# A streaming encoder step: row groups of the query projection reordered, bisections of tiles 1 to 7 rehosted, the sample's A batches dealt among its last B batches

**Profile.** How to read it: one execution, slowest core, us unless ns; L and a number is a source line. 1 busy time by engine, 2 the same in 40 slices (tenths; PEclk the granted TensorE clock), 3 DMA queues, 4 the chain that set the end, 5 groups by cost and what they waited for, 6 DMA issues and landing times. The chain is left out here.

```text
span 3735.2 us, 50774 instructions
## 1 busy us (share of the span) xinstructions
PE 3428.3 (92%) x19481; PEld 2927.8 (78%) x19481; DVE 2078.3 (56%) x3631; ACT 1911.4 (51%) x3105; POOL 254.8 (7%) x450
## 2 busy tenths in 40 slices
PE   8997998656899799999999789999998999999998
PEld 6886877335788688877888688888887888799997
DVE  4334566795565677677666555555554433543334
ACT  2223574774565587776775355565553333332232
POOL 0000001000011100011000100110001000100000
PEclk9998999876999999999999899999999999999999
DMA  5557444853631323343332721111113322421211
GB/s 164 155 143 236 144 134 134 295 183 98 162 78 52 141 91 118 123 147 117 106 110 85 237 54 45 48 46 41 24 63 129 108 91 90 135 91 68 91 68 51
DMA packets 236323, 419.52 MB, mean 112 GB/s; under 512 B 33120, under 2 KB 134112, under 8 KB 227136
## 3 DMA queue, kind: packets, MB, share of 16 engines
q1 hardware_dynamic: 196192, 338.38, 28.4%
q0 software_dynamic: 15712, 66.83, 5.4%
q10 hardware_dynamic: 24192, 11.24, 1.4%
HBM read 335.69 MB, written 80.12 MB: 111 GB/s over the span
## 5 line engine op out<-in xcount | busy, mean ns | idle before, releaser
L1413 PE MATMUL rPV<-rV,rPTr 128*128 128x64 f32 (+1 forms) x2592 | 337.6, 272 | 1.9 <-ACT rPTr L1481 1.9
L1413 PEld LDWEIGHTS rPV<-rV,rPTr 128*128 128x128 f32 x2592 | 327.4, 192 | 11.0 <-DVE rO L1570 1.8
L1481 ACT ACTIVATE rPTr<-rTP 128x512 f32<-128x512 f32 (+1 forms) x360 | 189.5, 553 | 269.9 <-PE rTP L1402 267.5
L2672 ACT ACTIVATE gRU<-rLG 128x512 f32<-128x512 f32 (+1 forms) x64 | 41.7, 652 | 498.0 <-PE rLG L2489 498.0
L2489 PE MATMUL rLG<-gA_hi,gW_hi 128*128 128x320 f32 (+2 forms) x784 | 223.0, 334 | 7.9 <-DVE gW_lo L2711 6.1
L2489 PE MATMUL rLG<-gA_hi,gW_lo 128*128 128x320 f32 (+2 forms) x784 | 222.5, 334 | 0.0
L1465 ACT ACTIVATE rX<-rX,rmx 128x1168 f32<-128x1168 f32 (+7 forms) x128 | 210.1, 1642 | 24.2 <-DVE rmx L1533 24.2
L2489 PE MATMUL rLG<-gA_lo,gW_hi 128*128 128x320 f32 (+2 forms) x784 | 222.5, 333 | 0.0
L2489 PE MATMUL pLG<-fA_hi,fW_hi 128*128 128x512 f32 (+1 forms) x544 | 208.3, 383 | 14.7 <-DVE fW_lo L2711 11.0
L1007 ACT ACTIVATE fajunk<-faS,fav 128x2064 int8<-128x2064 f32 (+4 forms) x120 | 205.4, 1712 | 11.7 <-DMA y<-fY 9.4
L2489 PE MATMUL pLG<-fA_hi,fW_lo 128*128 128x512 f32 (+1 forms) x544 | 207.6, 382 | 0.0
(11 more groups left out here) (474 smaller groups left out, 8814.8 us busy)
## 6 DMA issues: line engine op xcount, KB each, us to landing
fW_raw<-w_up SPq DMA_DIRECT2D x32, 1024.0 KB, 5.1
fW_raw<-w_down SPq DMA_DIRECT2D x32, 1024.0 KB, 5.0
gW_raw<-w_up SPq DMA_DIRECT2D x32, 1024.0 KB, 5.1
gW_raw<-w_down SPq DMA_DIRECT2D x32, 1024.0 KB, 4.9
qT<-qOUT SPq DMA_DIRECT2D x40, 512.0 KB, 3.3
sKB<-cache_kb SPq DMA_DIRECT2D x8, 2048.0 KB, 11.1
sVB<-cache_vb SPq DMA_DIRECT2D x8, 2048.0 KB, 11.4
kT<-ktz ACTq DMA_DIRECT2D x17, 640.0 KB, 4.8
```

The lines of the kernel that those rows point to most:

```text
L1413: mm = pe.matmul(pv[:, 0:size], PTr[n % 3][:, j - 4 * k, :], V[:, j, a:a + size], start=(j == 0), stop=(j == blk[t] - 1))
L1481: act.activation(PTr[n % 3][:, 0:size, :], TP[bank_use[("p", n)] % 2][:, 0:size, :], ACT.Copy).then_inc(s_pt, 1)
L2672: act.activation(RU[:, 0:nt * P].rearrange("p (n w) -> p n w", n=n), UP[f % 2][:, 0:n, 0:width], ACT.Relu).then_inc(s_ru, 1)
```

**Starting point.**

| | us |
|---|---|
| median of three runs | 3733.44 |
| profiled execution, its own time | 3736.99 |
| its span in the profile | 3735.2 |
| TensorE busy | 3428.3 (92%) |
| VectorE busy | 2078.3 (56%) |
| ScalarE busy | 1911.4 (51%) |
| GpSimd busy | 254.8 (7%) |

**Reference program.**

```python
def _dsa_attend(qa, qi, wi, qpos, qchunk, ka, va, ki, kpos, kchunk, k_top):   # attention A
    rel = jax.nn.relu(jnp.einsum('bqhd,bld->bqhl', qi, ki) * (D_IDX ** -0.5))
    score = jnp.einsum('bqhl,bqh->bql', rel, wi * (H_I ** -0.5))
    score = jnp.where(adm[None], score, -jnp.inf)
    _, sel = lax.top_k(score, k_top)                     # 256 keys of each query
    ...
    logits = jnp.einsum('bqhd,bqkd->bqhk', qa, k_sel) * (DH_A ** -0.5)
    logits = logits - _alibi_slopes(H_A)[None, None, :, None] * dist[:, :, None, :]
    p = jax.nn.softmax(jnp.where(valid[:, :, None, :], logits, -jnp.inf), axis=-1)
    return jnp.einsum('bqhk,bqkd->bqhd', p, v_sel)

def _diff_attend(qb, qpos, qchunk, kb, vb, kpos, kchunk, lam):                # attention B
    logits = jnp.einsum('bqhcd,blhcd->bhcql', qb, kb) * (DH_B ** -0.5)
    logits = logits - _alibi_slopes(H_B)[None, :, None, None, None] * dist
    p = jax.nn.softmax(jnp.where(adm, logits, -jnp.inf), axis=-1)
    return jnp.einsum('bhql,blhe->bqhe', p[:, :, 0] - lam * p[:, :, 1], vb)
```

**Modification.**

- The projection takes the row group of tiles 4 to 7 first and that of tiles 0 to 3 fourth. Query buffers go from 3 to 2, and the row factors RB are loaded per group, in two buffers.
- Tiles 5, 6, 7 are bisected during the projection, from step 16 on, three turns a step. ScalarE counts, GpSimd moves the midpoint. Tiles 1 to 4 are bisected during the sample's attention in the same way, in pairs that take turns, each with a row buffer of its own; VectorE bisects none there, but closes all seven.
- The sample's index scores take two batches at once (4 units in place of 8), each in half of the array.
- The sample's own selection is spread over 4 batches in place of 6, and the A batches are dealt among the last B batches; each A batch waits for its own values.

```diff
@@ project_queries
-    GROUPS = [(0, TG), (3 * TG, TG), (2 * TG, TG), (TG, TG), (SEQ, P)]
+    GROUPS = [(TG, TG), (3 * TG, TG), (2 * TG, TG), (0, TG), (SEQ, P)]
-    XR, RAW, WR, OUTS, QIS, ACCS = 10, 6, 4, 3, 3, 4
+    XR, RAW, WR, OUTS, QIS, ACCS = 10, 6, 4, 3, 2, 4
-        RB = sb("RB", [P, NT * P])
+        RB = [sb(f"RB{i}", [P, TG]) for i in range(2)]
-        FIRST_TURN = QBLK + QBLK // 2
+        FIRST_TURN = QBLK + 6
+        TURNS = (1, 4, 7)
+            pool.wait_ge(s_pow, HALVINGS)
+            for s in range(STEPS):
+                for c in TURNS:
+                    if turn(s, c) is not None:
+                        i, h = turn(s, c)
+                        if h == 0:
+                            pool.wait_ge(s_bd, BD * (tiles.index(early.tiles[i]) + 1))
+                        relay_move(pool, early, i, h, powers, bd)
+                for j in range(len(tiles)):
+                    if last_unit[j] in units_of(s):
+                        scored(j)
-                    if c % 4 == 2:
-                        turn(2 * (s - FIRST_TURN) + c // 4)
+                    if c in TURNS and turn(s, c) is not None:
+                        i, h = turn(s, c)
+                        relay_count(act, early, i, h, (i - 1, HALVINGS - 1) if i > 0 and h == 0 else None)
@@ new functions
+def relay_count(act, relay, i, h, last):
+    if last is not None:
+        act.wait_ge(relay.s_count[last[0]], last[1] + 1)
+    mid, cnt = relay.v[i][:, 2:3], relay.v[i][:, 3:4]
+    if h == 0:
+        act.wait_ge(relay.s_load[i], 16)
+    else:
+        act.wait_ge(relay.s_mid[i], h)
+    act.activation(relay.junk[:, 0:relay.keys(i)], relay.row(i), ACT.Sign, bias=mid if h else 0.0, scale=-1.0,
+                   accum_out=cnt).then_inc(relay.s_count[i], 1)
+def relay_move(pool, relay, i, h, powers, bounds):
+    n, t = relay.keys(i), relay.tiles[i]
+    mid, cnt, step = (relay.v[i][:, k:k + 1] for k in (2, 3, 4))
+    widths = relay.widths[i]
+    if h == 0:
+        pool.tensor_scalar(widths[:, :], powers[:, :], bounds[:, t:t + 1], None, ALU.mult)\
+            .then_inc(relay.s_width[i], 1)
+    if h == HALVINGS - 1:
+        return
+    pool.wait_ge(relay.s_count[i], h + 1)
+    pool.tensor_scalar(step, cnt, n - 2 * TOPK + 0.5, 0.5, ALU.is_le, ALU.subtract).then_inc(relay.s_step[i], 1)
+    pool.wait_ge(relay.s_step[i], h + 1)
+    if h == 0:
+        pool.wait_ge(relay.s_width[i], 1)
+        pool.tensor_scalar(mid, step, widths[:, 0:1], None, ALU.mult).then_inc(relay.s_mid[i], 1)
+    else:
+        pool.tensor_scalar(mid, step, widths[:, h:h + 1], mid, ALU.mult, ALU.add).then_inc(relay.s_mid[i], 1)
@@ attend_sample
-    PLAN = [(0, 0)] * 2 + [(2, 4)] * (B - 2) + [(1, 1), (4, 1)] * (B - 2) + [(1, 3), (4, 5)] * 2 + [(4, 5)] * B
+    ORDER = [(0, b) for b in range(5)] + [(1, 0), (0, 5), (1, 1), (0, 6), (1, 2), (1, 3), (0, 7)]\
+        + [(1, b) for b in range(4, B)]
+    SPAN = 4
+    at_b = {b: g for g, (kind, b) in enumerate(ORDER) if kind == 0}
+    PLAN = [(0, 2)] * 2 + [(2, 2)] * (B - 2) + [(4, 1)] * 10 + [(3, 1)] * 16 + [(0, 2)] * 6
+    TURNS = [(i, h) for a in range(0, len(hosted), 2) for h in range(HALVINGS) for i in (a, a + 1)]
             def logits(g):
-                kind, b = divmod(g, B)
+                kind, b = ORDER[g]
-                if b >= B // 2:
-                    for c in range(2 * b - B, 2 * b - B + 2):
+                if 2 <= b < 2 + B // 2:
+                    for c in range(2 * b - 4, 2 * b - 2):
+            def scores(c):
+                pe.wait_ge(s_kt2, 2 * c + 2)
+                pe.wait_ge(s_ka[2 * c], 16)
+                pe.wait_ge(s_ka[2 * c + 1], 16)
+                if c > 0:
+                    pe.wait_ge(s_ir, c)
                 for a, size in banks:
+                    for r in range(2):
+                        mm = pe.matmul(LG[r * DH:(r + 1) * DH, a:a + size],
+                                       QI[DH:P, 2 * c + r, 0:H_I, :].rearrange("p h i -> p (h i)"),
+                                       KA[DH:P, 2 * c + r, a:a + size], start=True, stop=True,
+                                       tile_position=(DH, r * DH))
                 mm.then_inc(s_il, 1)
-                if b == 0:
-                    pe.wait_ge(s_va, 32 * B)
+                else:
+                    pe.wait_ge(s_va[b], 32)
@@ streaming_step
-FIRST = [1, 2]
-EARLY = [7, 6, 5], [4, 3]
+FIRST = [5, 6, 7]
+EARLY = [1, 2, 3, 4]
```

More of the change, by code:

```diff
@@ L505, in project_queries @@
         s_c = sem("s_c")
+        s_rb = [sem(f"s_rb{i}") for i in range(2)]
         s_wr = [sem(f"s_wr{i}") for i in range(WR)]
@@ L526, in project_queries, with turn @@
         BD = 4
-        FIRST_TURN = QBLK + QBLK // 2
+        FIRST_TURN = QBLK + 6
+        TURNS = (1, 4, 7)
         s_pow = sem("s_pow")
-        early = Chain(rows.tiles, rows.S, rows.v, rows.widths,
-                      sb("junk", [P, max(n_of[t] for t in rows.tiles)], mybir.dt.int8), limits, sem("s_pick"),
-                      [sem(f"s_row{i}") for i in range(len(rows.tiles))])
+        early = Relay(rows.tiles, rows.S, rows.v, rows.widths,
+                      sb("junk", [P, max(n_of[t] for t in rows.tiles)], mybir.dt.int8),
+                      *([sem(f"s_{name}{i}") for i in range(len(rows.tiles))]
+                        for name in ("row", "width", "count", "step", "mid")))
+        def turn(s, c):
+            k = len(TURNS) * (s - FIRST_TURN) + TURNS.index(c)
+            return divmod(k, HALVINGS) if 0 <= k < len(early.tiles) * HALVINGS else None
         def stored(engine, s):
@@ L561, in load_w, with load_rb @@
                 sp.dma_start(w_raw[k % WR], w[:, BLOCKS[k], :, :]).then_inc(s_wr[k % WR], 16)
+            def load_rb(gi):
+                a, size = GROUPS[gi]
+                if gi >= 2:
+                    sp.wait_ge(s_q, (gi - 1) * QBLK)
+                sp.dma_start(RB[gi % 2][:, 0:size], rinv[N_META + a:N_META + a + size, 0].partition_broadcast(P))\
+                    .then_inc(s_rb[gi % 2], 16)
             sp.dma_start(gain_sb[:, :], gain).then_inc(s_gain, 16)
@@ L571, in _ @@
                 load_w(k)
-            sp.dma_start(RB[:, :], rinv[N_META:ROWS, 0].partition_broadcast(P)).then_inc(s_c, 16)
+            load_rb(0)
+            load_rb(1)
             sp.dma_start(W[:, :, :], kv[N_META:N_META + SEQ, KV:KVW].rearrange("(t p) h -> p t h", p=P))\
@@ L601, in _ @@
                     store(s - 1)
+                if 0 < gi < NGR - 1 and bi == 1:
+                    load_rb(gi + 1)
             store(STEPS - 1)
@@ L622, in _, with scored @@
             halving_widths(pool, powers, s_pow)
-            most_below(pool, limits, early.tiles, s_pow)
             for j in range(QIS):
                 index_queries(j)
-            for j, t in enumerate(tiles):
+            def scored(j):
+                t = tiles[j]
                 pool.wait_ge(s_bd, BD * j + 2)
@@ L702, in high_part @@
                                QF[s % 2][:, :].rearrange("p (t q) -> p t q", q=P), ACT.Copy).then_inc(s_qhi, 1)
[L704 to L711, removed]
             act.wait_ge(s_gain, 16)
@@ L790, in evict @@
                 if s == 0:
-                    dve.wait_ge(s_c, 48)
+                    dve.wait_ge(s_c, 32)
+                if bi == 0:
+                    dve.wait_ge(s_rb[gi % 2], 16 * (gi // 2 + 1))
                 if gi == NGR - 1:
@@ L992, in picking_plan, with keys, row @@
     assert len(closed) == act_tiles + dve_tiles + early, (len(sections), bisected, closed)
+    return act_plan, dve_plan, order, [closed[key] for key in order]
+@dataclass
+class Relay:
+    tiles: list
+    S: list
+    v: list
+    widths: list
+    junk: object
+    s_load: list
+    s_width: list
+    s_count: list
+    s_step: list
+    s_mid: list
+    s_pick: object = None
+    def keys(self, i):
+        return N_META + P * (self.tiles[i] + 1)
+    def row(self, i):
+        return self.S[i][:, 0:self.keys(i)]
@@ new lines, in closing_plan @@
+def closing_plan(sections, turns, early, lag):
+    act_plan, dve_plan, order = [], [], []
+    turns = list(turns)
+    bisected, closed = {("early", i): -1 for i in range(early)}, {}
+    closing, mask_free = None, 0
+    for s, (count, slots) in enumerate(sections):
+        act_plan.append(turns[:count])
+        del turns[:count]
+        for i, h in act_plan[s]:
+            if h == HALVINGS - 1:
+                bisected["act", i] = s
+        dve = []
+        for _ in range(slots):
+            if closing is None and mask_free <= s:
+                ready = [key for key in bisected if key not in closed and bisected[key] < s]
+                if ready:
+                    closing = (min(ready, key=lambda key: (bisected[key], key)), 0)
+                    order.append(closing[0])
+            if closing is not None:
+                (kind, i), part = closing
+                dve.append((kind, i, part))
+                closing = ((kind, i), part + 1)
+                if part + 1 == len(CLOSE_PARTS):
```

(113 more changed lines are left out.)

31 lines of the change are left out of this document (14 added, 17 removed).

**Outcome.** The edit cost 0.61% of the run time.

The changed kernel takes 3753.99 us (median of five runs, 3753.12 to 3756.23) against 3731.96 us before in the same comparison: ratio 1.0061, 95% interval 1.0050 to 1.0072, so 22 us slower. The profiled execution spans 3754.3 us.

The account below looks back on a forecast made before the run. TensorE was taken to bound the projection, VectorE the sample's B batches, nothing its A batches. Jobs ending near 873 instead of 885 us, 2 us from index scores and 1 from the projection's end made 15 us: 3718 us, range 3697 to 3736.

Parts of the forecast that it names:

- the longer counts for tiles 5 to 7 go where ScalarE has room, and I give this stage 0 to 3 us: Projection of queries: TensorE-bound at 46.36 of 50 us, matmuls unchanged in number, so the stage was given 0 to 3 us.
- the way to the other side: Sample's 12 jobs and projection: ScalarE counts or GpSimd's answer stop TensorE 1.5 us more each; 3748 us; slower 0.10.
- GpSimd's small step, taken as 187 ns: Small steps after ScalarE's counts go to GpSimd at 187 ns each, fast enough between two tiles taking turns.
- 14 predicted: Sample's own selection: its cast, at 789 us before, comes earlier, so the A batches may start near 775 us.
- 12 were predicted: Sample's attention: the twelve remaining jobs end near 873 instead of 885 us.
- 711 us + 63 us + 2 us in each of four batches: Sample's own selection: starts at 711 us, needs about 63 us alone on VectorE, plus 2 us a batch for taking logits.
- the 775 us that the sum went on with: Sample's stage: A batches may start near 775 us, with four B batches done rather than six.
- 4 us of stalls: Sample's twelve remaining jobs: stalls added to TensorE's 94 us of work, ending near 873 us.
- every batch waits in turn for the counts dealt into it: Sample's A batches, 791 to 887 us: given as the reason no engine is full there, TensorE 68.60 of 96 us.
- the 2 us that I gave them: Sample's index scores, halved: perhaps 2 us gained.

**Why the prediction was wrong.**

Predicted were 3718 us (3697 to 3736) and a gain; measured were 3754 us, 22 us slower than before and outside the range.

**The main cause.** Three counts of 1.2 us, each followed by 0.8 us of waiting for GpSimd's answer, were dealt into the first step of the projection's last row group, where TensorE has about 2.7 us of work. ScalarE reached them late, since it had first stood 3.3 us for a result of VectorE, and ran them in one piece. The relu behind them came late, TensorE stopped for 4.2 us at 620 us, and its granted clock fell from 1.00 to 0.50 (2.4 to 1.2 GHz) and stayed there to the group's end, although TensorE was then busy for 10 us of every 10. The group took 57 us. With these counts one step earlier, and the loads of index queries issued earlier, it took 32 us at full clock, and the kernel took 3734.86 us instead of 3753.99. Of the 25 us that the group lost, 4 are the stop; the other 21 I put down to the clock, which fits 44 us at half of it. The kernel before, given nothing but ten small copies on ScalarE at that place, stopped for 4.23 us, fell to 0.50 as well, and went from 3734.04 to 3753.11 us.

The Trainium skill, in "TensorE: Matmul & The Clock Gate", section "HAM oscillation — how this bites in real kernels", has a wait for a DMA between bursts of matmuls drop the clock, so that what follows starts cold. The traces agree in kind: each fall in the projection, once its matmuls ran steadily, goes with a stop, though the stops here wait for a relu or for queries. In Part 1 the same page of the Trainium skill also has sustained activity release the clock again; here 44 us with TensorE 99% busy (43.64 of 44.00, from 624 to 668 us) stayed at 0.50, and the measurement decides.

**A second stop lay behind the first.** With the counts moved alone, the kernel took 3739.75 us. In its profile TensorE stopped for 1.5 us at 637 us for the queries of tile 3, because there were two query buffers in place of three and GpSimd issued the load 6 us after the buffer was free, and the clock fell there. With it removed as well the kernel took 3734.86 us; that step of 5 us is small beside the runs' spread (ratio to the kernel before 0.9995, 0.9984 to 1.0007, in place of 1.0019, 1.0005 to 1.0033). Removing it alone gave nothing (3760.47 us).

**The step that failed** is "the longer counts for tiles 5 to 7 go where ScalarE has room, and I give this stage 0 to 3 us". It was judged by ScalarE's busy time, 32.69 of 50 us. ScalarE had room on average, but not at a change of group. There it first stands for VectorE's last result (2.9, 3.9 and 3.3 us at 438, 533 and 618 us); then its counts and relus come one behind the other, and TensorE waits for the relu: 2.6, 3.9 and 4.2 us, its three longest waits for a relu. In the short steps of the last group it cannot make that up. The stage ended 33.7 us later. I had named late relus as the way to the other side, with 1.5 us lost in each of many places, a loss of 15 us in all, and nothing in it for the clock; most of the loss was one stop, and the clock multiplied it.

**A term that was mis-sized:** GpSimd's small step, taken as 187 ns. That was one row of another operation. Measured are 219 ns and 355 ns for the two steps, and ScalarE stands about 0.8 us from a count's end to the next. In the sample's attention two tiles take turns and hide most of it (14.1 us of waits over 96 counts, 10.0 us of it once). In the projection one tile is bisected at a time and each count waits for the last. Before the last group TensorE's waits for a relu rose from 5.5 to 12.4 us (2.6 us at 445 us, 3.9 us at 542 us), and the clock stood at 0.50 after each of these two (445.5 to 448.8 us, 541 to 547.8 us). This stays in the kernel that keeps its clock in the last group, where the waits sum to 14.4 us. There the projection up to that group is 19 us longer and the group 8 us shorter, since index products of larger tiles moved forward. That leaves about 11 us of loss, of which 9 are these waits and the rest, the clock after them among it, is not split further.

**What came out as forecast, in part by luck:** the sample's attention. The selection ended 14 us sooner after the first logits (83.6 us against 97.3; 14 predicted), and first to last logits took 170.7 us against 183.3, 12.6 us less where 12 were predicted. VectorE's busy time over about that stretch fell from 159.0 of 184 us to 104.0 of 171 us. But the numbers agree better than the reasoning. The selection was put at 711 us + 63 us + 2 us in each of four batches, which is 782 us and not the 775 us that the sum went on with; measured, it took 60.6 us in place of 78.6 but began 4 us later after the first logits. And the sum had the A batches gain by starting earlier, with 4 us of stalls; TensorE stood 17.9 us for the selection in one piece. The gain is not the dealing's: with the batches in the old order and all else changed the kernel took 3756.21 us, the same within the noise. In that run nothing waited for the selection, the eight B batches took longer than in the kernel before (108.7 against 99.6 us) and the eight A batches much less (56.8 against 83.7 us), with VectorE busy for 21.6 us in place of 67.1. That points to the counts taken out of the A batches, as the prediction had it in its other half ("every batch waits in turn for the counts dealt into it"). The counts taken off and the selection in four batches were not tried apart. The halved index scores gave more than the 2 us that I gave them: 34 us from the first score to the first logits in place of 39, of which the later start of that stage after the projection (22.5 against 18.6 us of gap) took back 4.

**The sum**, in profiled executions, from the first matmul of the projection to the last logits, after against before: 19 us up to the last group, 17 in it, 4 in the gap, -5 in the index scores, -13 in the batches: 22 us. With both stops removed it is -6 us in the profiled execution, which is one of the fastest of its kernel; the median is that of before.

**What to carry to other kernels.**

Work that shares an engine with a step on TensorE's path has to be fitted to the shortest step that it falls into, with its waits: in the changed kernel three counts of 2 us cost waits of 1.6 us at most in most steps of 8 to 9 us, waits of 2.6 and 3.9 us where the engine had first stood for another, and 25 us in a step of 3. A stop of TensorE is priced with the clock that follows it and the work that is left in that stretch, not by its length; look at the granted clock in windows of 10 us after every stop. When a repair brings back only part, look in its trace for the next stop in the same stretch.

**What the runs showed of the hardware that I had not expected.**

- Stops of 1.5, 2.2 and 4.2 us in the last group were each followed by the half clock. Elsewhere in the changed kernel stops of 1.3 to 1.6 us were not (clock 1.00 in the windows around 485, 505 and 600 us), and after the stop of 3.9 us at 542 us the clock was back within 10 us (0.66 from 540 to 550 us, then 1.00). Stops of nearly one length went both ways: after 2.04 us at 486 us the clock fell in the kernel with both stops removed (0.83 from 480 to 490 us), after 2.02 us at 491 us it did not in the kernel with the counts moved alone (1.00 from 490 to 500 us).
- At the half clock, narrow matmuls (128 columns, with short index products between them) kept TensorE 99% busy for 44 us without bringing the clock back; the delayed kernel before, whose index products there are up to 1040 keys long, stood at 0.50 from 610 to 640 us and was at 0.97 from 640 to 650 us. The same narrow matmuls at full clock kept it, as long as nothing stopped them (three windows at 1.00, 82 to 89 matmuls in 10 us).
- A narrow matmul starts 0.11 us after the last at full clock and 0.21 us at half; GpSimd's steps on one column of 128 took 219 and 355 ns, hardly less than ScalarE's small steps of 294 and 386 ns before, and add a hand-over each way.
